# A decoder layer on eight cores: own projection and third value block dealt out between inverse levels two and three, x evicted by VectorE, x1 transposed in halves, weights loaded in 1 MB pieces

## What was changed

Seven edits. The own projection's halves move ahead of level 2 and behind the first half of value block 2, whose second half moves between the two jobs of level 3. `x` is evicted by VectorE instead of ScalarE, and the lists around it are reordered. In `o` the compressed part is added last, in two matmuls. The last half of the residual sum, its transposes and their evictions are made in two halves, and `q` runs over the even chunks of x1 first. Weights come in 21 pieces of 1 MB, two in flight, instead of 42 of 0.5 MB, four in flight. The gathers' dots are turned into coefficients in chunks of 2, straight behind the second dot of a chunk, instead of chunks of 4 with the coefficients one dot later (the last two chunks were of 2 already).

```diff
     tensor:
-        ("half", "kvv", 0), ("w32", 1), ("kvv", 0), ("p32", 1), ("half", "vb", 2), ("w32", 2), ("vb", 2), ("p32", 2), ("half", "own"),
-        ("w32", 3), ("own",), ("p32", 3), ("half", "h1"), ("w32", 4), ("h1",), ...
+        ("half", "kvv", 0), ("w32", 1), ("kvv", 0), ("p32", 1), ("half", "own"), ("w32", 2), ("half", "vb", 2), ("p32", 2), ("own",),
+        ("w32", 3), ("vb", 2), ("p32", 3), ("half", "h1"), ("w32", 4), ("h1",), ...
-        ... ("sc",), ("vtok", 0), ("vtok", 1), ("x",), ("pt", 0), ("xt",), ("pt", 1),
-        ("r0",), ("pt", 2), ("r0t",), ("pct",), ("pt", 3), ("og",), ("o",), ("ot",), ("y", 0), ("y", 1), ("h2t",)] + routed
+        ... ("sc",), ("vtok", 0), ("x",), ("vtok", 1), ("pt", 0), ("xt",), ("pt", 1),
+        ("r0",), ("pt", 2), ("r0t",), ("pt", 3), ("og",), ("pct",), ("o",), ("ot",), ("y", 0), ("y", 1), ("h2t", 0), ("h2t", 1)] + routed
     vector:
-        ("p32", 2), ("vb", 2), ("w32", 3), ("own",), ("p32", 3), ("ownr",), ("w32", 4), ("p32", 4), ...
-        ("sc",), ("rr", 1), ("vtok", 1), ("xt",), ("pcs",), ("og",), ("norm",), ("y", 0), ("y", 1), ("h2t",)] + routed
+        ("p32", 2), ("own",), ("w32", 3), ("p32", 3), ("vb", 2), ("w32", 4), ("ownr",), ("p32", 4), ...
+        ("sc",), ("x",), ("rr", 1), ("xt",), ("vtok", 1), ("pcs",), ("og",), ("norm",), ("y", 0), ("y", 1), ("h2t", 0), ("h2t", 1)] + routed
     scalar:
-        ("s", 0), ("s", 1), ("r1t",), ("s", 2), ("s", 3), ("kvv", 1), ("sc",), ("vtok", 0), ("x",), ("pt", 0), ("pt", 1), ("r0",),
-        ("pt", 2), ("r0t",), ("pct",), ("pt", 3), ("o",), ("ot",), ("h2t",)] + routed
+        ("s", 0), ("s", 1), ("r1t",), ("s", 2), ("kvv", 1), ("s", 3), ("sc",), ("vtok", 0), ("pt", 0), ("r0",),
+        ("pt", 1), ("r0t",), ("pt", 2), ("pt", 3), ("pct",), ("o",), ("ot",), ("h2t",)] + routed
...
-AHEAD = 4
+AHEAD = 2
-for name, n in (("gk3", 2), ("own", 8), ("w1_0", 4), ("w1_1", 4), ("gq", 4), ("wout", 8),
-                ("wq0_0", 4), ("wq0_1", 4), ("wq1_0", 4), ("wq1_1", 4)):
+for name, n in (("gk3", 1), ("own", 4), ("w1_0", 2), ("w1_1", 2), ("gq", 2), ("wout", 4),
+                ("wq0_0", 2), ("wq0_1", 2), ("wq1_0", 2), ("wq1_1", 2)):
...
-CHUNKS = [(i, i + 4) for i in range(0, ALL - 4, 4)] + [(ALL - 4, SPLIT), (SPLIT, ALL)]
+CHUNKS = [(i, i + 2) for i in range(0, ALL, 2)]
...
                 elif kind == "o":
-                    mm(b[:, 0:P], VBD[0:32].rearrange("p g d -> p (g d)"), PCT[0:32, :], start=True, stop=False)
...
+                    for g in range(GROUPS):
+                        d = slice(g * DH, (g + 1) * DH)
+                        last = mm(b[d, 0:P], VBD[0:32, g], PCT[0:32, :], start=False, stop=True)
...
                 elif kind == "h2t":
-                    warm(b, 2)
-                    evacuated(pe, "y", 1)
-                    transposes(b, [X[:, f * P:(f + 1) * P] for f in range(2)])
+                    if T == 0:
+                        warm(b, 2)
+                    pe.wait_ge(s["x1_half"], 1)
+                    if T == 1:
+                        evacuated(pe, "y", 1)
+                    transposes(b, [X[:, T * P:(T + 1) * P]])
                 elif kind == "q":
-                    evacuated(pe, "h2t")
...
-                    for c in range(DC):
-                        for j in range(JJ):
+                    for f in range(2):
+                        evacuated(pe, "h2t", f)
+                        for c in range(f, DC, 2):
+                            for j in range(JJ):
...
                 elif kind == "y":                                   # VectorE
-                    release(v.tensor_tensor(X, X, b[:, 0:YW], ALU.add), *job)
+                    if T == 0:
+                        release(v.tensor_tensor(X, X, b[:, 0:YW], ALU.add), *job)
...
+                    v.tensor_tensor(X[:, 0:P], X[:, 0:P], b[:, 0:P], ALU.add).then_inc(s["x1_half"], 1)
+                    release(v.tensor_tensor(X[:, P:YW], X[:, P:YW], b[:, P:YW], ALU.add), *job)
...
-                if n > CHUNKS[made][1] or n == CHUNKS[made][1] and n >= SPLIT:
+                if n + 1 == CHUNKS[made][1]:
                     coefficients(made)
                     made += 1
```

More of the change, by code:

```diff
@@ L153, in orders @@
     tensor = first + [
[2 rows of a table removed]
+        ("half", "kvv", 0), ("w32", 1), ("kvv", 0), ("p32", 1), ("half", "own"), ("w32", 2), ("half", "vb", 2), ("p32", 2), ("own",),
[1 row of a table added]
         ("w5",), ("gq",), ("c2k",), ("c2v",), ("p5",), ("half", "vb", 3), ("gqt", 0), ("gqt", 1), ("qt",),
         ("w6",), ("vb", 3), ("kc",), ("kq",), ("p6",), ("kqt",), ("lq",), ("kct",), ("s", 0), ("s", 1), ("half", "kvv", 1),
[1 row of a table removed]
-        ("r0",), ("pt", 2), ("r0t",), ("pct",), ("pt", 3), ("og",), ("o",), ("ot",), ("y", 0), ("y", 1), ("h2t",)] + routed
[1 row of a table added]
+        ("r0",), ("pt", 2), ("r0t",), ("pt", 3), ("og",), ("pct",), ("o",), ("ot",), ("y", 0), ("y", 1), ("h2t", 0), ("h2t", 1)] + routed
     lead = [first[n] for n in (0, 3, 1, 2)] + first[4:13]
     vector = lead + [
[3 rows of a table removed]
-        ("vtok", 1), ("xt",), ("pcs",), ("og",), ("norm",), ("y", 0), ("y", 1), ("h2t",)] + routed
[3 rows of a table added]
+        ("vtok", 1), ("pcs",), ("og",), ("norm",), ("y", 0), ("y", 1), ("h2t", 0), ("h2t", 1)] + routed
     scalar = lead + [
-        ("kvct", 0), ("kvct", 1), ("inverse", 0), ("vb", 0), ("kvv", 0), ("inverse", 1), ("vb", 1), ("inverse", 2), ("vb", 2),
-        ("own",), ("inverse", 3), ("h1",), ("kt", 0), ("kt", 1), ("h1t",), ("w5",), ("inverse", 4), ("gq",), ("p5",), ("qt",), ("w6",), ("gqt", 1), ("kc",), ("kq",), ("vb", 3),
-        ("s", 0), ("s", 1), ("r1t",), ("s", 2), ("s", 3), ("kvv", 1), ("sc",), ("vtok", 0), ("x",), ("pt", 0), ("pt", 1), ("r0",),
-        ("pt", 2), ("r0t",), ("pct",), ("pt", 3), ("o",), ("ot",), ("h2t",)] + routed
+        ("kvct", 0), ("kvct", 1), ("inverse", 0), ("vb", 0), ("kvv", 0), ("inverse", 1), ("vb", 1), ("inverse", 2),
+        ("own",), ("inverse", 3), ("vb", 2), ("h1",), ("kt", 0), ("kt", 1), ("h1t",), ("w5",), ("inverse", 4), ("gq",), ("p5",), ("qt",), ("w6",), ("gqt", 1), ("kc",), ("kq",), ("vb", 3),
+        ("s", 0), ("s", 1), ("r1t",), ("s", 2), ("kvv", 1), ("s", 3), ("sc",), ("vtok", 0), ("pt", 0), ("r0",),
+        ("pt", 1), ("r0t",), ("pt", 2), ("pt", 3), ("pct",), ("o",), ("ot",), ("h2t",)] + routed
     gpsimd = [("kx", 0), ("kx", 1), ("kk", 1), ("rot", 0), ("rot", 1), ("own",), ("c2k",), ("gqt", 1), ("lq",), ("rr", 0), ("kvv", 1), ("rr", 1), ("og",), ("ss",)]
@@ L390, in build @@
                  "egs_ready bg_ready eg_ready darg_ready dexp_ready conv_ready silu_ready norms_ready l2_ready "
-                 "ti_init acb_ready inv_zero ti_diag tt_diag tt_off qconv_ready qsilu_ready sqq_ready nq_ready qd_ready nr1_ready rr_ready ends_ready xk_gain xk_mean "
+                 "ti_init acb_ready inv_zero ti_diag tt_diag tt_off qconv_ready qsilu_ready sqq_ready nq_ready qd_ready nr1_ready rr_ready x1_half ends_ready xk_gain xk_mean "
                  "xk_rstd kr_ready xq_mean xq_gain xq_rstd xr_ready gate_exp y_ready kc_mean kc_rstd kcr_ready scm_ready "
@@ L888, in run @@
                 elif kind == "o":
-                    evacuated(pe, "pct")
-                    evacuated(pe, "c2v")
-                    mm(b[:, 0:P], VBD[0:32].rearrange("p g d -> p (g d)"), PCT[0:32, :], start=True, stop=False)
                     for t in range(NT):
@@ L897, in run @@
                         for k in range(NT):
-                            last = mm(b[g * DH:(g + 1) * DH, 0:P], VSW[:, k, 2 * br + g], PT[u][:, k], start=False,
-                                      stop=br == 1 and k == NT - 1)
+                            mm(b[g * DH:(g + 1) * DH, 0:P], VSW[:, k, 2 * br + g], PT[u][:, k], start=br == 0 and k == 0, stop=False)
+                    evacuated(pe, "pct")
+                    evacuated(pe, "c2v")
+                    for g in range(GROUPS):
+                        d = slice(g * DH, (g + 1) * DH)
+                        last = mm(b[d, 0:P], VBD[0:32, g], PCT[0:32, :], start=False, stop=True)
                     end(last)
@@ L916, in run @@
                 elif kind == "h2t":
-                    warm(b, 2)
-                    evacuated(pe, "y", 1)
-                    transposes(b, [X[:, f * P:(f + 1) * P] for f in range(2)])
+                    if T == 0:
[4 more added lines that the diff above has]
+                    transposes(b, [X[:, T * P:(T + 1) * P]])
                 elif kind == "q":
-                    evacuated(pe, "h2t")
                     for i in range(2):
                         landed(pe, f"wq{T}_{i}")
-                    for c in range(DC):
-                        for j in range(JJ):
-                            last = mm(b[rows(j), 0:256], H2T[:, c % 2, (c // 2) * OWN:(c // 2 + 1) * OWN],
-                                      WQ[T][j // 2][:, c, j % 2], start=c == 0, stop=c == DC - 1)
+                    for f in range(2):
```

(34 more changed lines are left out.)

## The computation

```python
def reference(x, ...):
    h = _rmsnorm(x, attn_norm)
    q_a, kv_a, gate_a, qkv_b, z_b, a_b, b_b = split(h @ w_in)
    o_a = _nsa(q_a, kv_a, gate_a, ...)            # compressed, selected and window attention
    o_b = _gdn(qkv_b, z_b, a_b, b_b, ...)         # conv, silu, inverse of (I + A), chunked delta rule
    x = x + concatenate([o_a, o_b]) @ w_out       # "x1"
    h = _rmsnorm(x, ffn_norm)
    # _peer: h @ w_query (2 halves), scores against subkeys, top 16 twice, top 16 of the sums
    # per token and pair of heads: act = gelu(h . u_tab[e]);  out += gate * act * v_tab[e]
    return x + _peer(h, ...)
```

## Where the time went without the edit

| What | Value |
|---|---|
| time, median of 3 (lowest, highest) | 234.51 us (234.18, 235.08) |
| the profiled execution's own time | 235.62 us |
| its span, slowest core (fastest core) | 233.4 us (226.4 us) |
| PE, PE weight load, DVE, ACT, POOL busy | 63%, 44%, 55%, 23%, 22% |
| hardware queue (weights), software queue (gathers) | 33.51 MB, 33.56 MB |
| DMA rate over the span | 288 GB/s |

### One profiled run, no edit

One profiled execution on the slowest core, in us unless ns is written; L12 is line 12 of the kernel. 1 busy time (PEld: TensorE's weight loads), 2 busy tenths in 40 slices (PEclk: granted clock), 3 DMA queues, 4 the chain that ended last, 5 costly groups with the idle time before them and its releaser, 6 DMA issues.

```text
span 233.4 us, 3854 instructions; the slowest of 8 cores (226.4 to 233.4 us)
## 1 busy us (share of the span) xinstructions
PE 147.4 (63%) x1466; PEld 103.4 (44%) x1466; DVE 127.8 (55%) x407; ACT 53.3 (23%) x125; POOL 52.3 (22%) x70
## 2 busy tenths in 40 slices
PE   8899999999997999979888200005406050605045
PEld 8678898987764568656553100002102020202022
DVE  0351577997984137861209844897444343444461
ACT  2252716144342466562011000200000000000000
POOL 5000000557001000140004773006505142230000
PEclk9999999999999799995898755556655555565557
DMA  6999999999999999999922999999999999999990
GB/s 135 266 326 315 341 320 306 280 277 257 303 248 275 335 273 294 204 350 268 298 81 46 337 302 277 321 350 348 323 354 334 347 334 345 345 336 350 329 383 25
DMA packets 13842, 67.31 MB, mean 288 GB/s; under 512 B 1536, under 2 KB 2176, under 8 KB 9472
## 3 DMA queue, kind: packets, MB, share of 16 engines
q1 hardware_dynamic: 8928, 33.51, 48.2%
q0 software_dynamic: 4896, 33.56, 42.4%
HBM read 66.93 MB, written 0.13 MB: 287 GB/s over the span
## 4 chain that ended last, share of the span: by engine, by line
DMA 69%; PE 9%; issue 8%; DVE 7%; SPq 3%; POOL 2%; ACT 1%
DMA W<-in_uv,E 23%; DMA W<-in_wq 12%; DMA W<-in_gk 11%; DMA W<-in_w 7%; DMA W<-in_wout 7%; DMA W<-in_own 6%; PE PS L952 4%; PE PS L926 3%; DMA W<-in_gq 3%; DVE E L1582 2%; POOL W L589 2%; SPq L450 1%; DVE E L1231 1%; ACT E L1077 1%; DVE E L1568 0%
## 5 line engine op out<-in xcount | busy, mean ns | idle before, releaser
L952 PE MATMUL PS<-W,E 128*32 128x256 f32 x256 | 26.7, 593 | 74.2 <-DVE E L1568 74.2
L1582 DVE SCALAR_TENSOR_TENSOR E<-W,PS 128x1024 f32<-128x1024 f32 x32 | 38.5, 1220 | 36.4 <-DMA W<-in_uv,E 36.4
L952 PEld LDWEIGHTS PS<-W,E 128*32 128x32 f32 x256 | 10.9, 160 | 89.9 <-DVE E L1568 51.8
L589 POOL DMA_INDIRECT W<-in_uv,E x30 | 28.3, 945 | 44.5 <-PE PS L952 34.4
L1124 ACT ACTIVATE E<-E 128x4 f32<-128x4 f32 (+1 forms) x9 | 1.8, 205 | 76.1 <-DVE E L1582 76.1
L511 POOL TENSOR_TENSOR E<-E,MHALF 128x1 f32<-128x1 f32 (+4 forms) x8 | 6.6, 822 | 51.6 <-DVE E L1467 14.2
L690 PE MATMUL PS<-E,W 128*128 128x256 f32 x64 | 15.0, 386 | 0.5 <-ACT E L1077 0.5
L695 PE MATMUL PS<-W,E 128*128 128x256 f32 x64 | 14.9, 383 | 0.2 <-DVE E L1418 0.2
L648 PE MATMUL PS<-E,W 128*128 128x256 f32 x64 | 14.4, 381 | 0.0
L1077 ACT ACTIVATE E<-PS 128x256 f32<-128x256 f32 (+5 forms) x25 | 9.2, 384 | 22.9 <-PE PS L926 9.6
L695 PEld LDWEIGHTS PS<-W,E 128*128 128x128 f32 x64 | 11.9, 190 | 2.2 <-DVE E L1418 0.6
(11 more groups left out here) (275 smaller groups left out, 244.5 us busy)
## 6 DMA issues: line engine op xcount, KB each, us to landing
W<-in_wq SPq DMA_DIRECT2D x16, 512.0 KB, 7.4
W<-in_own SPq DMA_DIRECT2D x8, 524.0 KB, 7.2
W<-in_w SPq DMA_DIRECT2D x8, 512.0 KB, 7.8
W<-in_wout SPq DMA_DIRECT2D x8, 512.0 KB, 7.8
W<-in_gk SPq DMA_DIRECT2D x3, 1024.0 KB, 17.0
W<-in_kv SPq DMA_DIRECT2D x1, 2048.0 KB, 22.2
W<-in_gq SPq DMA_DIRECT2D x4, 512.0 KB, 7.4
W<-in_xkv SPq DMA_DIRECT2D x3, 520.0 KB, 10.0
```

Source lines behind the costliest of these rows:

```text
L589: g.indirect_dma_start(pair(n), None, dram["uv"], bass.IndirectOffsetOnAxis(EROW[:, n:n + 1], 0)).then_inc(row_in[n % RING], 16)
L952: last = mm(b[rows(j), 0:YW], COEFZ[:, n], ring(n, 1)[:, j * YW:(j + 1) * YW], start=n == 0, stop=n == ALL - 1)
L1582: v.scalar_tensor_tensor(four(JUNK[n % 2]), four(ring(n, 0)), 1.0, PS[:, k:k + JJ, 0:YW], ALU.mult, ALU.mult, accum_out=DOTS[:, n:n + 1]). ...
```

## Expected

Up to q, TensorE and a chain of short steps bound it; behind the expert search, the gathers. About 1.6 us before q plus 0.3 us at the tail took 234.5 us to 232.6 us; range 229.8 to 235.2 us.

## Timing with the edit

Run time went down by 1.3%.

| | before | after |
|---|---|---|
| time, median of 4 (lowest, highest) | 234.34 us (233.59, 235.08) | 231.48 us (231.21, 231.96) |
| ratio, 95% interval | | 0.9872 (0.9829 to 0.9915) |
| profiled execution: own time, span | 235.62, 233.4 us | 231.46, 229.7 us |
| spans of the eight cores | 226.4 to 233.4 us | 225.7 to 229.7 us |

The kernel became 1.3% faster, 2.9 us by the medians. Medians are of all executions; the ratios and their intervals leave out executions in a second, slower state that any kernel can fall into, so a ratio can differ from that of two medians by some 0.2%.

A forecast was written before the change was run, and what follows sets the result against it.

The forecast's parts named there:

- "I take 0.9 us" for x and o: Before q: x leaves on VectorE without waiting behind ScalarE's four evictions, and o no longer waits for the compressed part; 0.9 us saved.
- The halved transposes: Just before q: transposes released by half of the last sum, q by half of the 0.42 us eviction; 0.4 us saved.
- The projection halves dealt out between the inverse levels: Before q: the dealt-out halves close small gaps between the levels; 0.3 us saved.
- The larger weight pieces: Weight loading before q: same bytes, DMA share already 0.97, TensorE still binds even at a higher rate; nothing counted.
- The way to the other side: Two pieces in flight run the queue short; last query weights some 4 us later, q's second half waits; 236.5 us.
- The chunks of two: Gather stretch: slots freed earlier into a full DMA; at the tail TensorE adds rows 24 to 29 sooner, 0.3 us saved.

## Looking back

### Why the prediction was right, and where its sum was short

The forecast was 232.6 us, 1.9 us less than 234.5; the measured median is 231.48 us, inside the range of 229.8 to 235.2 us, with a ratio of 0.9872 (0.9829 to 0.9915). The direction and the place were right; one term was left out. That the sum came as near as it did owes something to luck: terms worth 1.0 us of its 1.9 us can't be seen in the time, and the term that it lacked (0.7% or 1.6 us, see below) made up for them.

**The main cause.** The gain comes from x, the 128x128 product of the delta rule that has to leave PSUM before the chain to the output projection can go on. With x evicted by VectorE and the new order around x and o (the attention's sum of values) alone, the kernel before went to a ratio of 0.9862 (0.9808 to 0.9915), the whole gain; with x merely given to VectorE, 0.9879 (0.9827 to 0.9931); with that part taken back from the changed kernel, 1.0062 (1.0020 to 1.0105). Two things stand behind it.

First, the chain is shorter. ScalarE's four evictions, 1.13 us together, no longer stand ahead of x. The prediction took 0.9 us for this; on cores with an undisturbed clock, the time from the first matmul of x to the first of the query projection (x to q) went from 12.9 to 13.0 us down to 11.9 us in the mean with this part alone, so 1.0 us.

Second, the clock, which was the missing term. Waiting for x, TensorE sat idle for 1.16 to 1.25 us among small matmuls, and on cores 0, 1, 2, 4 and 6 of the kernel before the granted clock then fell to one half (1.2 GHz), on the four even cores for some 7 us. On core 0, o took 2.03 us where it took 1.14 on core 3, and the output projection 4.56 instead of 3.66 us; x to q took 15.1 to 15.3 us on the even cores and 12.9 to 13.0 on cores 3, 5 and 7, so a long fall costs 2.3 us. Over all profiles, one execution of each kernel, the clock fell to one half between 100 and 112 us on 11 of 24 cores in the three kernels that had the idle stretch (the kernel before, it with the larger pieces, and the changed one with x back on ScalarE), and on none of 40 in the five that had not. Filling the stretch with four useless matmuls, nothing else changed, gave 0.9933 (0.9885 to 0.9981). So about half of the gain is clock by that ratio, though its interval allows from a sixth to nine tenths. The Trainium skill, "TensorE: Matmul & The Clock Gate", section "HAM oscillation — how this bites in real kernels", says that TensorE is throttled again when short groups of matmuls alternate with waits for a DMA of 3 to 5 us. In kind the trace agrees; in size it does not, as the fall came behind a single wait of 1.24 us.

**The step that failed.** "I take 0.9 us" for x and o counted durations at one speed. The rows of before had the low clock in plain sight: the page's PEclk read 5 in slice 18, and on the slowest core the output projection took 4.82 us, on core 3 3.66. The slowest core sets the time, and there this step was worth 1.0 + 2.3 us by these figures. Slowest core against slowest, x to q fell from 15.3 to 11.3 us, which holds the 0.4 us of the halved transposes too. The first gather started 4.9 us earlier there (124.4 to 119.5 us), but 1.7 us of that is a later start of x on that core of before, and 0.8 us went the other way to the clock of 0.81 behind q; in the mean of the cores it was 2.6 us (121.1 to 118.5).

**The halved transposes, forecast at 0.4 us.** As large as forecast in the trace: from the first matmul of the output projection to the first of the query projection 4.9 us, against 5.3 us on undisturbed cores of before. In the time it can't be seen: the ratio is 0.9872 with all parts, and 0.9862 with the part around x and o alone.

**The projection halves dealt out between the inverse levels, forecast at 0.3 us.** Not found. x's first matmul started at 98.96 us in the mean of the cores before, and at 98.92 us after; but in five other profiles with the old order that mean lay between 98.9 and 99.9 us, so 0.3 us could not be told from it.

**The larger weight pieces, forecast at nothing.** Right: alone, 0.9983 (0.9940 to 1.0027). The way to the other side, in which two pieces in flight let the queue run short and the second half of the query projection waits, with 236.5 us, didn't come. With the pieces alone the DMA was half idle on one core from 69 to 76 us, and no core waited. A wait of the second half for its weights stood in the kernel before already (1.42 and 2.40 us on cores 1 and 7), and on core 6 of the changed one (1.89 us). The first gather hardly follows it: it came 7.8 us behind the start of the query projection on the cores with 1.42 and 1.89 us, as on cores without a wait, and 8.2 us on core 7, where the clock fell as well.

**The chunks of two, forecast at 0.3 us at the tail.** The last dot to the last matmul went from 3.7 to 3.3 us in the mean, the size forecast; in five other profiles with the old chunks the mean was 3.4 to 3.7 us, so 0.1 to 0.4 us is as much as can be said. Whether the time shows it was not tried alone. The gather stretch itself stayed: from the first gather to the last dot 102.3 us in the mean before, 102.8 after, and between 150 and 190 us the DMA share is 0.99 in both.

**What went downstream.** The mean core's first gather came 2.6 us sooner and its last dot 2.0 us (223.3 to 221.3). The slowest core's span fell by 3.7 us, the fastest core's by 0.7: the change moved the slow cores up to the others more than it moved all of them.

**What stays open.** The worth of the clock is known only within 0.2 to 1.1%. Cores 3, 5 and 7 of the kernel before had the same idle stretch (1.16 to 1.25 us) and no fall; what decides between them is open. Why the other parts together cost 0.6% without the new order is open. And x's first matmul still starts between 97.7 and 100.4 us on different cores of one execution, a spread that the change did not remove. Falls of the clock to one half, for 3.4 us and once for 6.8 us between 69 and 84 us, go with it: on the 18 cores of all profiles that had one, x started at 100.5 us in the mean, on the other 46 at 98.8 us. That was seen but not tested.

### What to carry to other kernels

When cores that run the same program differ by several us ahead of a bound they share, compare the granted clock window by window on each core before adding up durations: a wait of 1.2 us among small matmuls cost 2.3 us more behind it on the cores where the clock fell. Give the eviction that TensorE waits for to the engine that is free at that moment, and where the wait can't be removed, fill it. Work that moves within an already full stretch (larger pieces, finer chunks) is worth only what its ends show.

### What the runs showed of the hardware

An idle stretch of 1.15 to 1.25 us on TensorE, with small matmuls around it, was followed by a fall to the lower clock on some cores and not on others, in one and the same program: five of eight cores in the kernel before, three of eight with the larger pieces, three of eight in the changed kernel with x back on ScalarE. Eight filling matmul instructions in 1.06 us kept it from falling on all sixteen cores seen. In the gather stretch of the changed kernel, with matmuls in bursts of 16, the clock is 0.50 throughout; before, with bursts of 32 between 190 and 225 us, it was 0.56.

In the profile of the changed kernel all four cores of die 0 went to a granted clock of 0.81 at 109.4 to 109.8 us, at the end of the output projection or just ahead of the query projection, and from the start of that to the first gather it took 8.7 us there against 7.8 to 8.0 us on die 1. The Trainium skill, "TensorE: Matmul & The Clock Gate", section "Seeing it yourself", tells of a peak-current limit of 13/16 for a whole die once a third core of it runs dense matmuls. The number 0.81 and the four cores of this profile agree with it. With x alone given to VectorE only cores 0 and 1 showed 0.81, from 110.4 us on, and cores 2 and 3 stayed at 1.00 at that point, so there the trace differs and the whole die was not taken. No run here tested what sets it off.
